# Second layer norm of the odd layers: statistics over 128 partitions by a tile of 1/512, root on ScalarE, inside the block's own step

## The diff under test

The sums of channels are replaced by four matmuls of a 128x128 bf16 tile of 1/512 (MEANB) with the bf16 copy of y over 256 rows, which leaves the mean on all partitions. VectorE subtracts it; ScalarE squares the centred y; four further matmuls give the variance on all partitions; ScalarE takes the root (Sqrt with EPS as bias), VectorE its reciprocal over 256 columns and the product. For prompt steps all of this, with the Silu and the product with the gate, is placed in the step's own part of every engine's stream; for the sample step it stands in the next step. GpSimd's part, DG and the f32 matmuls are gone.

```diff
 PE   def odd(st):
          inproj(st, 0)
+         if st.prev.kind == "s": ln_mean(st.prev)
          inproj(st, 1)
-         ln_bcast(st.prev)
+         if st.prev.kind == "s": ln_var(st.prev)
          inproj(st, 2)
 ...
              inproj(st, 4)
-             stats(st)
+             ln_mean(st)
              h_turn(st.nx, 1)
              inproj(st, 5)
+             ln_var(st)
+        def ln_mean(st):
+            for g in range(4):
+                ins = pe.matmul(ML[:, 0:st.n], lhsT=MEANB[:, :], rhs=g4(st, YBF)[:, g, :], start=(g == 0), stop=(g == 3))
+        def ln_var(st):
+            for g in range(4):
+                ins = pe.matmul(ML[:, 256:256 + st.n], lhsT=MEANB[:, :], rhs=g4(st, YSQ)[:, g, :], start=(g == 0), stop=(g == 3))
 ACT
+        def ln_square(st):
+            a.wait_ge(*S.yc.at(st.si))
+            a.activation(out=g4(st, YSQ), in_=yn4(st), func=AF.Square)
+        def ln_dev(st):
+            a.wait_ge(*S.lnv.at(st.si))
+            a.activation(out=RST[:, 0:st.n], in_=ML[:, 256:256 + st.n], func=AF.Sqrt, bias=EPSC[:, :])
 ...
-            a.activation(out=g4(st, YSQ), in_=YN, func=AF.Square)
             h_evac(st.nx, 0)
-            a.activation(out=LST[:, 0:4:k], in_=ML[:, 0:4:k], func=AF.Identity, scale=1.0 / 512)
             h_evac(st.nx, 1)
             if st.kind == "p":
+                ln_square(st)
                 gd_silu(st)
+                ln_dev(st)
+                ln_silu(st)
 DVE
+        def ln_center(st):
+            v.tensor_tensor(out=YN, in0=YN, in1=ML[:, 0:st.n].unsqueeze(1).broadcast_to([128, 4, st.n]), op=ALU.subtract)
+        def ln_scale(st):
+            v.wait_ge(*S.dev.at(st.si))
+            v.reciprocal(out=RST[:, 0:st.n], in_=RST[:, 0:st.n])
+            v.tensor_tensor(out=YN, in0=YN, in1=RST[:, 0:st.n].unsqueeze(1).broadcast_to([128, 4, st.n]), op=ALU.mult)
 ...
-            ln_rows(st.prev)
-            y_d(st.prev)
+            if st.prev.kind == "s":
+                ln_scale(st.prev)
+                y_d(st.prev)
 ...
             v.tensor_copy(out=g4(st, YBF), in_=yn4(st))
             if st.kind == "p":
+                ln_center(st)
                 gate(st)
-            v.tensor_tensor(out=DG[:, 0:4:k, :], in0=IDENT..., in1=LRS..., op=ALU.mult)
+                ln_scale(st)
             # T0 = mix * gain + bias, then YB[:, 0:4] = T0 * G
+            if st.kind == "p":
+                y_d(st)
```

More of the change, by code:

```diff
@@ L47 @@
 SIGNALS = (
-    "pp", "ht", "lns", "lnb", "rsum",
-    "px", "zc", "tap", "msp", "mso", "ga", "gb", "hev", "th", "sgc", "nt", "vn_a", "yn0", "ysq", "lst", "sgd", "yn1", "cdo",
+    "pp", "ht", "lnm", "lnv", "rsum",
+    "px", "zc", "tap", "msp", "mso", "dev", "ga", "gb", "hev", "th", "sgc", "nt", "vn_a", "yn0", "ysq", "sgd", "yn1", "cdo",
     "xeh_a",
     "setup", "pxh", "ph", "a1", "a2", "d", "fix", "sxh", "sx", "sh", "y3", "h", "og", "xn", "gm", "y", "yb",
-    "xeh", "xe", "gh", "cdf", "bst", "mv", "nmr", "ybf", "ldg", "mt", "ym", "yn", "yd", "vs", "wm", "wmb", "bias",
-    "vep", "rsp", "veo", "rso", "ve", "rs", "lt", "lrs", "wp4",
+    "xeh", "xe", "gh", "cdf", "bst", "mv", "nmr", "ybf", "yc", "rst", "mt", "ym", "yn", "yd", "vs", "wm", "wmb", "bias",
+    "vep", "rsp", "veo", "rso", "ve", "rs", "wp4",
     "c_id", "c_par", "c_w", "c_dw", "gpre", "gpost", "pw", "px_in", "sx_in", "xe_in", "gbb", "rv",
@@ L178, in emit @@
     ONESF = sb("ONESF", [128, 128])
-    ONESB = sb("ONESB", [128, 1], BF16)
+    MEANB = sb("MEANB", [128, 128], BF16)
     PAR = sb("PAR", [128, 88])
-    DG = sb("DG", [128, 4, 128])
+    RST = sb("RST", [128, 256])
     PH = sb("PH", [128, 4, 15])
@@ L188, in emit @@
     MSO = SM[:, 6:8]
+    EPSC = SM[:, 18:19]
     VEO = SM[:, 8:10]
@@ L193, in emit @@
     NMR = SM[:, 16:18]
[L194 to L198, removed]
     MHALF = SM[:, 32:34]
@@ L354, in h_turn @@
             ins.then_inc(*S.ht.up((st.si, ti)))
[L356 to L364, removed]
         def even(st):
@@ L406, in conv @@
             ins.then_inc(*S.pp.up((st.si, "conv")))
-        def stats(st):
+        def ln_mean(st):
             pe.wait_ge(*S.ybf.at(st.si))
+            if st.prev.par == 1:
+                pe.wait_ge(*S.yc.at(st.prev.si))
+            for g in range(4):
+                ins = pe.matmul(ML[:, 0:st.n], lhsT=MEANB[:, :], rhs=g4(st, YBF)[:, g, :], start=(g == 0), stop=(g == 3))
+            ins.then_inc(*S.lnm.up(st.si))
+        def ln_var(st):
             pe.wait_ge(*S.ysq.at(st.si))
             if st.prev.par == 1:
[L412 to L418, removed]
+                pe.wait_ge(*S.rst.at(st.prev.si))
+            for g in range(4):
+                ins = pe.matmul(ML[:, 256:256 + st.n], lhsT=MEANB[:, :], rhs=g4(st, YSQ)[:, g, :], start=(g == 0), stop=(g == 3))
+            ins.then_inc(*S.lnv.up(st.si))
         def odd(st):
             inproj(st, 0)
+            if st.prev.kind == "s":
+                ln_mean(st.prev)
             inproj(st, 1)
-            ln_bcast(st.prev)
+            if st.prev.kind == "s":
+                ln_var(st.prev)
             inproj(st, 2)
@@ L466, in pe_program @@
                 odd(st)
-        ln_bcast(steps[-1])
         outproj(steps[-1], 0)
@@ L495, in post_square @@
             if st.par == 1:
-                a.wait_ge(*S.lns.at(st.si))
+                a.wait_ge(*S.lnv.at(st.si))
             else:
@@ L513, in h_evac @@
             copy(H[:, st.si % 2, :, ti * 128:(ti + 1) * 128], HT[:, :, :]).then_inc(*S.hev.up((st.si, ti)))
+        def ln_square(st):
+            a.wait_ge(*S.yc.at(st.si))
+            a.wait_ge(*S.mso.at((st.prev.si, st.prev.nt - 1)))
+            a.activation(out=g4(st, YSQ), in_=yn4(st), func=AF.Square).then_inc(*S.ysq.up(st.si))
+        def ln_dev(st):
+            a.wait_ge(*S.lnv.at(st.si))
+            if st.prev.par == 1:
+                a.wait_ge(*S.yn.at(st.prev.si))
+            a.activation(out=RST[:, 0:st.n], in_=ML[:, 256:256 + st.n], func=AF.Sqrt, bias=EPSC[:, :]).then_inc(*S.dev.up(st.si))
         def ln_silu(st):
-            if st is None or st.par == 0:
-                return
             YN = yn4(st)
-            a.wait_ge(*S.yn.at((st.si, 1)))
+            a.wait_ge(*S.yn.at(st.si))
             for g in range(4):
@@ L544, in even @@
             copy(g4(st, T0), u4(st, "c")).then_inc(*S.zc.up(st.si))
-            ln_silu(st.prev)
             if st.si == 0:
@@ L583, in odd @@
                              func=AF.Copy, scale=2.0).then_inc(*S.xeh_a.up(st.si))
+            if st.prev.kind == "s":
+                ln_square(st.prev)
             a.wait_ge(*S.pp.at((st.si, "zb")))
+            if st.prev.par == 1:
+                a.wait_ge(*S.lnv.at(st.prev.si))
             a.wait_ge(*(S.xe if st.prev.par == 1 else S.yb).at(st.prev.si))
@@ L588, in odd @@
             a.activation(out=g4(st, T6), in_=u4(st, "zb"), func=AF.Tanh, scale=0.5).then_inc(*S.th.up(st.si))
-            ln_silu(st.prev)
+            if st.prev.kind == "s":
+                ln_dev(st.prev)
+                ln_silu(st.prev)
             a.wait_ge(*S.pp.at((st.si, "gc")))
@@ L626, in odd @@
             ins.then_inc(*S.yn0.up(st.si))
-            a.wait_ge(*S.yn0.at(st.si))
-            a.wait_ge(*S.mso.at((st.prev.si, st.prev.nt - 1)))
-            a.activation(out=g4(st, YSQ), in_=YN, func=AF.Square).then_inc(*S.ysq.up(st.si))
             h_evac(st.nx, 0)
[L631 to L635, removed]
             h_evac(st.nx, 1)
             if st.kind == "p":
+                ln_square(st)
                 gd_silu(st)
+                ln_dev(st)
+                ln_silu(st)
         pre_square(steps[0])
@@ L647, in act_program @@
                 odd(st)
-        ln_silu(steps[-1])
         post_square(steps[-1], 0)
@@ L675, in post_rows @@
             v.tensor_tensor(out=x, in0=x, in1=o, op=ALU.add).then_inc(*S.xn.up((st.si, ti)))
-        def ln_rows(st):
-            if st is None or st.par == 0:
-                return
+        def ln_center(st):
             YN = yn4(st)
-            rb = ML[:, 0:st.n].unsqueeze(1).broadcast_to([128, 4, st.n])
-            mb = ML[:, 256:256 + st.n].unsqueeze(1).broadcast_to([128, 4, st.n])
-            v.wait_ge(*S.lnb.at(st.si))
+            v.wait_ge(*S.lnm.at(st.si))
+            v.wait_ge(*S.yn0.at(st.si))
+            v.wait_ge(*S.ybf.at(st.si))
+            v.tensor_tensor(out=YN, in0=YN, in1=ML[:, 0:st.n].unsqueeze(1).broadcast_to([128, 4, st.n]),
+                            op=ALU.subtract).then_inc(*S.yc.up(st.si))
+        def ln_scale(st):
+            YN = yn4(st)
+            v.wait_ge(*S.dev.at(st.si))
+            v.reciprocal(out=RST[:, 0:st.n], in_=RST[:, 0:st.n]).then_inc(*S.rst.up(st.si))
+            v.wait_ge(*S.rst.at(st.si))
             v.wait_ge(*S.ysq.at(st.si))
-            v.tensor_tensor(out=YN, in0=YN, in1=rb, op=ALU.mult).then_inc(*S.yn.up((st.si, 0)))
-            v.wait_ge(*S.yn.at((st.si, 0)))
```

(14 more changed lines are left out.)

## The program it belongs to

```python
def layer_norm(x, g, b):
    mu = jnp.mean(x, axis=-1, keepdims=True)
    xc = x - mu
    return xc * lax.rsqrt(jnp.mean(xc * xc, axis=-1, keepdims=True) + EPS) * g + b

def conformer_conv_mixer(za, zb, gd, hist, dw_w, dw_b, ln_g, ln_b):
    glu = za * jax.nn.sigmoid(zb)
    y, new_hist = causal_depthwise_conv(glu, hist, dw_w)      # 31 taps, 512 channels
    y = layer_norm(y + dw_b, ln_g, ln_b)                      # over the 512 channels
    return jax.nn.silu(y) * jax.nn.silu(gd), new_hist

def odd_layer(x, ...):
    h = rms_norm(x, pre_g)
    u, v, gc, za, zb, gd = jnp.split(h @ w_in, 6, axis=-1)    # 1024 -> 6*512
    yc, vn = chunk_sgu_mixer(u, v, gc, ...)                   # its layer norm of v is not touched
    yd, new_d = conformer_conv_mixer(za, zb, gd, ...)
    return x + rms_norm(jnp.concatenate([yc, yd], -1) @ w_out, post_g), new_d, vn
```

## Where the time went without the edit

| what | value |
|---|---|
| time, median of 3 runs | 1251.95 us |
| profiled execution, its own time | 1253.79 us |
| span of the profile, slowest core | 1252.7 us |
| granted clock of TensorE, mean of that core | 0.969 |
| busy: PE, VectorE, ScalarE, GpSimd | 89%, 57%, 38%, 15% |
| one odd step of 256 rows in the steady part | 35.8 us |
| in such a step, TensorE: column sums L416 and spreading L362 | 0.54 us and 1.06 us |
| one VectorE operation over 128x1024 f32 (L685) | 1.22 us |
| Silu over the four groups, ScalarE (L521) | 2.07 us |
| TensorE waits in all: for YB L695, for HB L662, for the DMAs of BIG before the conv | 39.5, 32.8 and 22.2 us |

### Its profile

The page is one execution under the profiler, slowest core; times in us unless marked ns, Lnnn a source line. Parts: engine busy times, 40 slices in busy tenths (PEclk is TensorE's granted clock), DMA queues, the critical chain, the costliest instruction groups (busy, mean ns, idle before and its releaser), DMA issues.

```text
span 1252.7 us, 28607 instructions; the slowest of 8 cores (1245.0 to 1252.7 us)
## 1 busy us (share of the span) xinstructions
PE 1116.1 (89%) x11128; PEld 860.3 (69%) x11164; DVE 719.4 (57%) x1059; ACT 478.0 (38%) x761; POOL 185.9 (15%) x388
## 2 busy tenths in 40 slices
PE   3599989999889978899889998999989997889994
PEld 2487777777767756777567787888767775677762
DVE  3367876774455543456466777677545554446554
ACT  2234334442344433344433443343334434244431
POOL 2022110112111011011211212011111110011100
PEclk9799999999999989999999999999989997999998
DMA  9967731239984355234699134122783244623221
GB/s 163 176 142 135 192 120 35 69 87 187 192 185 115 92 133 140 59 97 123 104 186 173 68 103 141 64 68 87 130 196 91 81 103 128 159 67 106 73 67 41
DMA packets 74757, 146.46 MB, mean 117 GB/s; under 512 B 10720, under 2 KB 44384, under 8 KB 74592
## 3 DMA queue, kind: packets, MB, share of 16 engines
q1 hardware_dynamic: 41056, 110.81, 29.6%
q0 software_dynamic: 33568, 33.82, 20.3%
HBM read 115.57 MB, written 40.50 MB: 125 GB/s over the span
## 4 chain that ended last, share of the span: by engine, by line
PE 63%; DVE 10%; DMA 9%; ACT 6%; issue 5%; SPq 5%; POOL 1%; DVEq 0%; ACTq 0%; POOLq 0%
PE U L309 40%; PE U L339 14%; PE U L404 5%; SPq L1116 4%; DMA RING<-w_in 3%; PE HT L353 2%; DMA BIG<-XEB 2%; ACT BIG L521 2%; DVE XEB L833 1%; ACT T L588 1%; DVE YB L695 1%; DMA BIG<-st_d 1%; DMA y_p<-XT 1%; DVE BIG L687 1%; DVE BIG L685 1%
## 5 line engine op out<-in xcount | busy, mean ns | idle before, releaser
L309 PE MATMUL U<-H,RING 128*128 128x256 bf16 (+1 forms) x6336 | 684.5, 269 | 11.6 <-DMA RING<-w_in 4.7
L309 PEld LDWEIGHTS U<-H,RING 128*128 128x128 bf16 x6336 | 592.3, 99 | 81.6 <-issue 14.1
L339 PE MATMUL U<-RING,YB 128*128 128x512 bf16 x1070 | 245.2, 388 | 40.4 <-DVE YB L695 39.5
L339 PEld LDWEIGHTS U<-RING,YB 128*128 128x128 bf16 x1088 | 107.3, 100 | 174.7 <-issue 59.2
L672 DVE SCALAR_TENSOR_TENSOR U<-U,SM,GPOST 128x1024 f32<-128x1024 f32 x68 | 87.8, 1291 | 62.7 <-POOL SM L973 62.0
L959 POOL TENSOR_SCALAR SM<-SM 128x2 f32<-128x2 f32 (+1 forms) x36 | 8.7, 243 | 727.4 <-ACT HB L486 727.4
L662 DVE SCALAR_TENSOR_TENSOR HB<-XT,SM,GPRE 128x1024 bf16<-128x1024 f32 x68 | 84.5, 1281 | 27.2 <-POOL SM L962 20.7
L503 ACT ACTIVATE T<-U 128x1024 bf16<-128x1024 f32 x68 | 69.5, 1022 | 70.1 <-PE U L339 69.7
L404 PE MATMUL U<-BIG,WP 128*32 128x256 bf16 (+1 forms) x2304 | 72.0, 288 | 26.0 <-DMA BIG<-XEB 22.2
L474 ACT ACTIVATE H<-HT 128x1024 bf16<-128x1024 bf16 x68 | 69.3, 1019 | 54.5 <-PE HT L353 54.5
L404 PEld LDWEIGHTS U<-BIG,WP 128*32 128x32 bf16 x2304 | 63.8, 103 | 36.9 <-issue 33.6
(11 more groups left out here) (90 smaller groups left out, 883.2 us busy)
## 6 DMA issues: line engine op xcount, KB each, us to landing
y_p<-XT SPq DMA_DIRECT2D x64, 512.0 KB, 3.5
RING<-w_in POOLq DMA_DIRECT2D x24, 1024.0 KB, 26.3
XT<-y_p SPq DMA_DIRECT2D x48, 512.0 KB, 5.0
BIG<-XEB SPq DMA_DIRECT2D x256, 71.8 KB, 2.1
XT<-xp SPq DMA_DIRECT2D x16, 512.0 KB, 5.9
RING<-w_out POOLq DMA_DIRECT2D x8, 1024.0 KB, 39.2
BIG<-XEB SPq DMA_DIRECT2D x32, 152.0 KB, 3.5
GPRE<-norm_pre SPq DMA_DIRECT2D x4, 512.0 KB, 7.1
```

The costliest lines, as they stand in the source:

```text
L309: ins = pe.matmul(u4(st, name)[:, g, :], lhsT=RING[:, slot(st, c), k, g * 128:(g + 1) * 128], rhs=H[:, st.si % 2, k, 0:st.n], start=(k == ...
L339: ins = pe.matmul(un(st, name)[:, hf * 512:(hf + 1) * 512], lhsT=YB[:, k, ti * 128:(ti + 1) * 128], rhs=RING[:, slot(st, 6 + hf), k, :], s ...
```

## A guess before measuring

It took XEB's DMAs as the floor and the norm's chain as delaying XEB: about +13 us (four-pass reciprocal) or -4 us (one pass) in twelve steps, -5 us in the first even step; sum 1243 to 1260, predicted 1257 us, range 1240 to 1272.

## On the chip

New time over old: 1.0041, so close to no change.

| what | before | after |
|---|---|---|
| time, median | 1250.85 us | 1256.14 us |
| ratio of the times, 95% interval | | 1.0041 (1.0028 to 1.0054) |
| span of the profiled execution, slowest core | 1252.7 us (core 6) | 1254.4 us (core 0) |
| VectorE, ScalarE, GpSimd busy | 719, 478, 186 us | 735, 529, 160 us |
| steady odd step, conv to conv, core 0 and core 1 | 35.81 and 35.81 us | 36.20 and 35.96 us |

The kernel became 0.4% slower. A few executions were slow ones, 4% and more above the others of the same kernel; the medians count them, the ratios and their intervals leave them out. The cores of one execution differ by some us, so timelines are compared on the same core 0 of both, whose spans are 1245.2 and 1254.4 us.

What follows compares the result with a forecast made beforehand.

Steps and rivals of the forecast that it cites:

- two terms of the sum: Time sum: about +13 us over twelve odd steps with a four-pass reciprocal; about -5 us in the first even step.
- The serial chain: Odd step, norm ahead of the next tanh and XEB: XEB can start 9.4 us plus the reciprocal after gd.
- The rival that the root needs no table of its own: ScalarE's root: no own table, or loads hidden in idle time; conv at the DMA floor, 1242 us; no separate chance given.
- The way from XEB to the conv: Steady odd step: from XEB's end to the last landing of its sixteen DMAs about 12.5 us, setting a floor.
- the loss of 13 us: Twelve odd steps: a four-pass reciprocal makes the conv 1.2 us later in each, about +13 us together.
- The bound on the gain: Steady odd step: DMAs let the conv start no sooner than 23.3 us after gd, gain about 0.4 us a step.
- TensorE alone: Odd step: without spreading and YB wait, plus 0.4 us net of matmuls, TensorE reaches the conv 22.6 us after gd.
- a reciprocal of one pass: VectorE's reciprocal over 256 columns as one 0.43 us pass: about -4 us over the run.
- four passes: VectorE's reciprocal over 256 columns, leaning to 1.7 us: conv 1.2 us later, about +13 us in twelve steps.
- The first even step: First even step behind an odd layer: loses its long wait for YB, about -5 us of 39.5 us.
- The tail after the last conv: Last step: its 9.1 us wait for YB stays, since nothing covers the chain there.

## Looking back

### Why the prediction was right in its result, and where its terms were off

The forecast was 1257 us in a range of 1240 to 1272 us; 1256.14 us was measured, 0.4% above the kernel before. The direction follows from a mechanism that the runs show. That the size agrees to 1 us is luck: two terms of the sum were too large by several us each, with opposite signs, and others were missing.

**The main cause.** The change takes a TensorE wait and matmuls away and puts a serial chain over ScalarE and VectorE in front of the next step's XEB (za times the gate of zb), which feeds the sixteen DMAs and through them the conv. That chain has two table loads (2 x 1.28 us) and a reciprocal (1.75 us) that the old norm did not have, and they are what turns a gain into a loss: without the table loads alone (the root left out) the kernel took 1226.04 us, with one pass in place of the reciprocal alone 1235.36 us, with both 1220.99 us, against 1250 us before and 1256.14 us as changed. So the new statistics and their place in the step are worth about 30 us, and root and reciprocal cost about 35 us of it back. For each of the two single edits the loss turns into a gain. The old place is no way out for them: with root, reciprocal and Silu put back into the next step the kernel took 1305.66 us.

**The serial chain: right.** The prediction put the start of XEB at 9.4 us plus the reciprocal behind the end of gd, the step's last input projection. With the measured 1.75 us that is 11.15 us; in the steady step of the changed kernel gd ends at 552.84 us and XEB starts at 563.98 us, 11.14 us later. Its named operations add to 8.5 us plus the reciprocal, so it had 0.9 us for the hand-overs between engines that it did not write out; in the trace the operations take 10.34 us and what lies between them 0.80 us. The reciprocal was bounded by one to four passes of a 0.43 us operation over 256 columns, leaning to four, 1.7 us: it was 1.75 us, 4.1 such passes. The Trainium skill, page "VectorE: DVE Perf Modes", section "First, the fixed hardware budget", gives reciprocal a repeat count of 8, from which 2.1 us had been estimated. The trace disagrees: from 128 to 256 columns the time rose from 0.950 to 1.753 us, 6.3 ns a column, against 1.04 ns for a plain product (0.426 us at 256 and 1.222 us at 1024), six times and not eight.

**The rival that the root needs no table of its own: refuted.** The trace holds 36 more loads of 1.283 us, none of them in idle time of ScalarE; 30.1 us of their 46.2 us came off when the root was left out and Identity stood in its place. By the Trainium skill, page "ScalarE: Activation LUTs", section "Table sets: the hidden batching unit", functions are loaded by named sets and sqrt has its own; the trace agrees, two loads a step where the kernel before had one in the whole run.

**The way from XEB to the conv: mis-sized by 0.8 us.** The prediction took 12.5 us from XEB's end to the last landing. In the changed kernel XEB ends at 565.20 us and the conv starts at 576.92 us, 11.7 us later. Of the difference 0.6 us is the issue itself: the sixteen DMAs were issued in 10.03 us, against 10.61 us in the trace of the kernel before that the prediction read, where single issues took up to 1.17 us and here at most 0.60 us. Why they were faster no run shows. The rest fits a landing time that had been added to the end of the last issue, where the trace counts it from its start (2.1 us). So the step grew by 0.4 us on core 0 and 0.15 us on core 1, not by the 1.2 us forecast; over the twelve steps that the prediction counted, the loss of 13 us was only some 2 to 5 us.

**The bound on the gain: wrong.** From the 12.5 us, and from XEB starting at the earliest 9.6 us behind gd, the prediction also drew a floor: the conv no sooner than 23.3 us after gd, the gain at most 0.4 us a step, 1242 us if the table loads cost nothing. Without the table loads XEB started 9.28 us after gd and the conv 22.24 us after it, the step was 1.45 us shorter than before, and the kernel took 1226.04 us. By the floor the change could give 0.8%; with the root and the reciprocal left out it gave 2.4% (1220.99 against 1250.18 us).

**Sums that do not come out.** For TensorE alone the prediction gives 22.6 us from gd to the conv; its own terms (23.7 less 1.06 less 1.45 plus 0.4) give 21.6 us, and without the table loads it was 21.7 us (22.24 us less the conv's wait of 0.51 us). Nothing in the forecast hung on it, since the floor of the DMAs was taken higher. For a reciprocal of one pass its terms give about -2 us in twelve steps and not -4 us. For four passes they give 1260 us; 1257 us lies below its own sum for the reciprocal that was measured.

**Terms that the sum did not have.** The stretches from one conv to the next, taken as means over the eight cores of the two profiled executions, show three that were left out. The sample step and the two after it became shorter, by 1.9, 2.5 and 1.2 us in the first odd layer and by 2.2, 0.8 and 1.1 us in the second: in the first layer of core 0 one wait of 3.39 us before the conv became 2.09 us before the output projection and 1.71 us before the conv, and the conv, which had run in 5.36 us behind the long wait (granted clock 0.67), took 3.71 us (1.00). Against that the last step of the first odd layer became 2.8 us longer. There the order of two engines' DMAs changed:

```profile
599.19 10.42 SPq L1116 DMA_DIRECT2D BIG<-XEB  x16
...
608.55 1.86 POOL L950 DMA_DIRECT2D RING<-w_in  x2
```

are the rows of the kernel before, and of the changed one:

```profile
601.48 10.52 SPq L1099 DMA_DIRECT2D BIG<-XEB  x14
...
605.08 1.83 POOL L952 DMA_DIRECT2D RING<-w_in  x2
...
618.59 6.29 PE L389 MATMUL U<-BIG,WP 128*32 128x256 bf16 x128 [6.33 <-DMA BIG<-XEB]
```

ScalarE no longer has the old Silu ahead of the squares that GpSimd waits for, so GpSimd issues the next layer's weight loads 3.5 us earlier, and XEB's DMAs start 2.3 us later: they now overlap, with the weights issued 3.6 us behind the first of XEB's DMAs and not 9.4 us. Their median time to landing in this step was 6.0 us, against 2.1 us before, the conv waited 6.33 us and then ran in 6.29 us instead of 3.71 us. No run changed this overlap alone, but two bear it out. Without the table loads the weights were issued 5.2 us behind, the DMAs took 4.6 us to landing, and the conv waited 6.67 us. With the second half of the norm back in the next step the weights came 11.2 us behind, the landing took 2.1 us, and the conv waited for nothing. Third, the first full odd step behind an even layer grew by 2.3 us in the first odd layer and not in the second, for a like wait (1.40 to 4.51 us on core 0).

**The first even step and the end.** From the last conv of the first odd layer to the first conv of the second, 5 us less were expected, and the mean over the cores fell by 0.8 us: the 4.29 us wait for YB before the output projection is gone on core 0, but TensorE came to it at 648.22 us instead of 647.80 us, because it had lost 6.3 us and the slower conv just before. The tail after the last conv was expected to stay; it became 1.8 us longer, with a wait for YB of 10.5 us against 9.1 us and a slower output projection behind it (9.84 against 8.16 us).

**What stays open.** The stretches of the profiled pair, summed as means over the cores, give 1.7 us less and not more, while the medians over all runs differ by 5.3 us. The profiled execution of the kernel before is the odd one: its cores took 1249.8 us on average, but 1243.7 us over seven others of the same kernel, timed later, against 1248.4 us over six of the changed kernel. By these the even cores lost 7.2 us and the odd ones 2.1 us, which has the order of the steady loss of 0.40 and 0.15 us a step. So the stretches above show where the time moved; which of them make up the net 5.3 us stays open, and no run was made to split it.

### What to carry to other kernels

An engine's idle share is no room for a serial chain: ask what the first thing behind the chain in each engine's program order is, and whether another engine waits for it. Here ScalarE was busy 38% of the time, and yet the table loads and the reciprocal, 4.3 us a step together with nothing to cover them, cost a tuned kernel the whole gain of a better norm. Before a function such as a root is brought into a loop, count the table switches per turn (two, not one) and price the form without a switch; and once a term is off the path (here once the step is 1.84 us shorter, as the table loads alone made it) a further saving gives nothing there.

### What the runs showed of the hardware

- SyncE's issue of DMAs differs by core: the sixteen DMAs of XEB were issued in about 10.03 us on even cores and in 9.79 to 9.83 us on odd ones, in steady steps of the changed kernel (median of one 0.591 and 0.575 us, in every kernel here), with the same 2.1 us to landing, and behind it the conv waited 1.05 us on even cores and 0.8 us on odd ones. As long as TensorE set the pace all eight cores had the same 35.81 us; once the DMAs did, steady steps were 36.20 us on the even cores and 35.96 us on most of the odd ones. The cores of one execution lay 13.0 us apart on average (six executions), in the kernel before 10.6 us (seven).
- In the kernel with the second half of the norm in the next step, behind waits of 4.5 to 6.7 us TensorE's granted clock was 0.70 to 0.81 over the output projection, which took 8.7 to 10.0 us and not 7.07 us. In the changed kernel two waits of 0.93 and 1.05 us, 11.6 us apart, left it at 1.00.
- A table switch took 1.28 us and nothing besides: the Sqrt started 0.01 us after its load ended, and the load 0.02 us after the Silu ahead of it.
